# Expert pairs of the picking stretch in split form, thirteen instead of eleven

**Trace summary.** How to read it: one execution, slowest core, us unless ns; L and a number is a source line. 1 busy time by engine, 2 the same in 40 slices (tenths; PEclk the granted TensorE clock), 3 DMA queues, 4 the chain that set the end, 5 groups by cost and what they waited for, 6 DMA issues and landing times. The chain is left out here.

```text
span 2891.8 us, 44593 instructions
## 1 busy us (share of the span) xinstructions
PE 2459.7 (85%) x18264; PEld 2376.0 (82%) x18264; DVE 1906.0 (66%) x3002; ACT 1087.7 (38%) x1510; POOL 193.6 (7%) x143
## 2 busy tenths in 40 slices
PE   2747999899999997769998999999994843696997
PEld 2747889899999997759897999999994843595997
DVE  5857977576666665758976675555554999454665
ACT  2404133444444443433133444444443321343443
POOL 0000056000000000000164000000000000000000
PEclk7878999999999998889999999999997965798998
DMA  6353533686666664314533775555553300251552
GB/s 248 116 204 111 180 104 110 197 299 226 231 227 226 226 233 149 102 58 152 163 109 109 248 254 183 182 181 181 181 182 115 127 34 0 73 175 59 165 185 88
DMA packets 132617, 462.24 MB, mean 160 GB/s; under 512 B 14848, under 2 KB 15104, under 8 KB 131840
## 3 DMA queue, kind: packets, MB, share of 16 engines
q1 hardware_dynamic: 131760, 457.84, 47.2%
q10 hardware_dynamic: 720, 2.54, 0.2%
HBM read 447.21 MB, written 13.11 MB: 159 GB/s over the span
## 5 line engine op out<-in xcount | busy, mean ns | idle before, releaser
L297 PE MATMUL banks<-normed_hi,ring_hi 128*128 128x256 f32 x2416 | 699.8, 290 | 135.8 <-DVE normed_lo L336 135.2
L1233 DVE TENSOR_TENSOR ring_lo<-ring,ring_hi 128x1024 fp32r<-128x1024 f32 x424 | 519.0, 1225 | 367.3 <-ACT ring_hi L1192 367.3
L298 PE MATMUL banks<-normed_lo,ring_hi 128*128 128x256 f32 x2416 | 691.8, 286 | 0.0
L299 PE MATMUL banks<-normed_hi,ring_lo 128*128 128x256 f32 x2416 | 691.4, 286 | 0.0
L1192 ACT ACTIVATE ring_hi<-ring 128x1024 fp32r<-128x1024 f32 x424 | 447.1, 1055 | 440.0 <-PE banks L311 274.5
L309 PE MATMUL banks<-work_lo,ring_hi 128*128 128x256 f32 x2048 | 581.2, 284 | 24.7 <-DVE work_lo L1253 24.7
L297 PEld LDWEIGHTS banks<-normed_hi,ring_hi 128*128 128x128 f32 x2416 | 472.4, 196 | 140.9 <-DVE normed_lo L336 138.0
L310 PE MATMUL banks<-work_lo,ring_hi 128*128 128x256 f32 x2048 | 580.9, 284 | 0.0
L311 PE MATMUL banks<-work_lo,ring_lo 128*128 128x256 f32 x2048 | 580.7, 284 | 0.0
L298 PEld LDWEIGHTS banks<-normed_lo,ring_hi 128*128 128x128 f32 x2416 | 472.4, 196 | 0.8
L299 PEld LDWEIGHTS banks<-normed_hi,ring_lo 128*128 128x128 f32 x2416 | 472.2, 195 | 0.0
(11 more groups left out here) (308 smaller groups left out, 2696.9 us busy)
## 6 DMA issues: line engine op xcount, KB each, us to landing
ring<-wstream SPq DMA_DIRECT2D x736, 512.0 KB, 3.3
arena<-wstream SPq DMA_DIRECT2D x80, 512.0 KB, 4.6
spill<-one_hots SPq DMA_DIRECT2D x44, 256.0 KB, 4.2
pool_and_keys<-spill SPq DMA_DIRECT2D x16, 256.0 KB, 4.3
rstd<-spill SPq DMA_DIRECT2D x14, 256.0 KB, 4.0
routes<-spill SPq DMA_DIRECT2D x14, 256.0 KB, 4.2
residual<-xT SPq DMA_DIRECT2D x1, 1024.0 KB, 5.5
arena<-mixconst SPq DMA_DIRECT2D x2, 512.0 KB, 4.7
```

The source lines that it names most:

```text
L297: pe.matmul(dst, w_hi[:, o], hi[:, k, :], start=(k == 0), stop=False)
L298: pe.matmul(dst, w_hi[:, o], lo[:, k, :], start=False, stop=False)
L299: mm = pe.matmul(dst, w_lo[:, o], hi[:, k, :], start=False, stop=(k == KD - 1))
L1233: dve.tensor_tensor(RING_LO[:, i % SLOTS, :], RING[:, i % SLOTS, :], RING_HI[:, i % HIGHS, :].bitcast(F32), ALU.subtract).then_inc(S("spli ...
```

**Starting point.**

| what | us |
|---|---|
| time, median of 3 runs (lowest, highest) | 2892.47 (2886.74, 2894.74) |
| profiled execution, its own time | 2894.57 |
| its span | 2891.8 |
| PE busy | 2459.7 (85%) |
| DVE busy | 1906.0 (66%) |
| ACT busy | 1087.7 (38%) |
| POOL busy | 193.6 (7%) |
| picking stretch of the first layer, 289.5 to 365.7: PE, DVE, ACT, POOL busy | 76.2, 75.2, 11.1, 0.0 |
| end of ScalarE's last copy of key scores in the first layer | 290.34 |
| mean of one ScalarE copy of a unit to its high part (128x1024) | 1.05 |

**Computes.**

```python
v1, i1 = lax.top_k(s1, 16); v2, i2 = lax.top_k(s2, 16)
cand = v1[..., :, None] + v2[..., None, :]          # 16 x 16 per token and head
top, pos = lax.top_k(cand, 16)
gate = softmax(top)
act = gelu(einsum('td,thkd->thk', h, expert_u[eidx]))
y = einsum('thk,thkd->td', gate * act, expert_v[eidx])
```

**Patch.** Pairs 0 to 12 are multiplied in split form in the picking stretch. ScalarE makes the high parts in three of the four buffers of `ring_hi` (the fourth holds the staged gelus), GpSimd subtracts to make the low parts in place, and TensorE does three matmuls per block. 24 pairs are now done ahead: 13 in the picking stretch and, as before, 11 during the groups.

```diff
-AHEAD = 22
-AHEAD_PICK = 11
+AHEAD = 24
+AHEAD_PICK = 13
...
                                 u = S_EXP + 2 * p + e
+                                if p < AHEAD_PICK:
+                                    n, dst = 2 * p + e, PS[:, 6 + p % 2, e * T:(e + 1) * T]
+                                    pe.wait_ge(S("ahead_split"), n + 1)
+                                    for k in range(KD):
+                                        o = slice(k * P, (k + 1) * P)
+                                        pe.matmul(dst, RING_HI[:, n % 3, o], H_HI[:, k, :], start=(k == 0), stop=False)
+                                        pe.matmul(dst, RING_HI[:, n % 3, o], H_LO[:, k, :], start=False, stop=False)
+                                        mm = pe.matmul(dst, RING_LO[:, u % SLOTS, o], H_HI[:, k, :], start=False,
+                                                       stop=(k == KD - 1))
+                                        if k == KD - 1:
+                                            mm.then_inc(units_used, 1)
+                                        yield
+                                    continue
...
-                    for p in range(6):
+                    def ahead_high(n):
+
+                        if n < 2 * AHEAD_PICK:
+                            u = S_EXP + n
+                            arrived(sc, base, u)
+                            if n >= 3:
+                                sc.wait_ge(units_used, used(base, u - 3))
+                            act.mark(sc.activation(RING_HI[:, n % 3, :], RING[:, u % SLOTS, :], ACT.Copy), "ahead_high")
+
+                    def ahead_pair(p):
+
+                        ahead_high(2 * p + 3)
+                        ahead_high(2 * p + 4)
                         ahead_gelu(p)
+
+                    for n in range(3):
+                        ahead_high(n)
+                    for p in range(7):
+                        ahead_pair(p)
                     act.wait("centred", 1)
                     act(sc.activation(GT, GT, ACT.Exp), "gate_exp")
-                    for p in range(6, 9):
-                        ahead_gelu(p)
+                    for p in range(7, 11):
+                        ahead_pair(p)
                     by_tile(0, SEL[:, 0, :])
-                    for p in range(9, AHEAD_PICK):
-                        ahead_gelu(p)
+                    for p in range(11, AHEAD_PICK):
+                        ahead_pair(p)
...
                 @block.gpsimd
                 def _(pool):
+                    for n in range(2 * AHEAD_PICK):
+                        u = S_EXP + n
+                        pool.wait_ge(S("ahead_high"), n + 1)
+                        pool.tensor_tensor(RING_LO[:, u % SLOTS, :], RING[:, u % SLOTS, :],
+                                           RING_HI[:, n % 3, :].bitcast(F32), ALU.subtract).then_inc(S("ahead_split"), 1)
```

**Estimate beforehand.** VectorE and TensorE were taken to finish the picking together, TensorE alone to bound the expert stage. Per layer +4 +11 -1.2 +0.4, about +14, against -11 gave +3; two layers +6, 2898 us, range 2874 to 2918.

**After the run.** The edit cost 0.87% of the run time.

The changed kernel takes 2917.35 us (median of 4 runs, 2912.98 to 2919.42) against 2892.39 us before: ratio 1.0087, 95% interval 1.0068 to 1.0106, so it is slower by about 25 us. Its profiled execution took 2918.05 us, its span is 2916.1 us.

What follows compares the result with a forecast made beforehand.

Steps and rivals of the forecast that it cites:

- Bounds: Picking stretch: VectorE and TensorE finish together, 365.89 and 365.68; expert stage later: TensorE alone, 240 of 240 us.
- Gain: Expert stage: two pairs per layer leave it, 48 matmuls or 5.76 us each, 11.5 us, say 11 net.
- Later start of TensorE: Start of the picking stretch: ScalarE copy, then GpSimd subtraction, make TensorE start about 4 us later.
- Price of one subtraction of GpSimd: Split in the picking stretch: estimated at twice the 1.04 us of 512 columns, 2.08 us.
- Exclusion: Picking stretch: GpSimd and VectorE exclude each other on two-input operations, stalling 1.5 us once, 5 per pair, 11 in all.
- VectorE's own delay: Picking stretch: VectorE itself waits about 8 us, which TensorE's delay covers.
- the sum: Per layer: +4 +11 -1.2 +0.4, about +14 against -11, so +3; two layers +6, or 2898 us.
- no difference to speak of: Whole kernel: predicted 2898 us; chance of a time within 0.3% was 0.35.
- the longer serial end: End of the picking stretch: a serial end costing +0.4 us per layer.
- thirteen split pairs are less work than eleven plain ones: TensorE in the picking stretch: 74.9 us against 76.1, counted as -1.2 us per layer.
- The other way to slower: Picking: GpSimd also alternates with VectorE's single-input searches, 4.1 us a subtraction, +31 against -11 per layer, 2932 us; slower: 0.33.

**Why the prediction came out as it did.**

The main cause of the measured slowdown is that GpSimd's subtraction of the low parts and VectorE's operations with two inputs from SBUF shut each other out, and TensorE waits for the subtractions. With the low parts copied by ScalarE instead (nothing subtracted), the same thirteen split pairs took 2876.56 us in place of 2917.35; with GpSimd kept and one input of only four picking operations moved to PSUM, 2884.23 us, the picking stretch of the layer 13.7 us shorter (the kernel before took 2890.44 us on the chip of these two). Point by point:

- Bounds: the readings that VectorE and TensorE end together in the picking stretch before the change (365.89 and 365.68 us), and that TensorE alone bounds the expert stage, were right. TensorE still has 240 of 240 us there.
- Gain: forecast 11 us per layer for two pairs taken out of the expert stage; measured 11.0 (766.2 to 755.2 us from the first one-hot to the end of the layer).
- Later start of TensorE, whose first unit now waits for a copy and a subtraction: forecast about 4 us, measured 4.07.
- Price of one subtraction of GpSimd, estimated at 2.08 us from a 512-column multiply of 1.04 us: measured 2.40, so the estimate was 13% low. VectorE does the same subtraction in 1.22 us. The Trainium skill, GPSIMD Engine Reference, section 4.1 Engine selection, has GpSimd about twice as slow on two-input elementwise work; 2.40 against 1.22 agrees.
- Exclusion: the forecast had GpSimd and VectorE shut each other out on two-input operations and TensorE stall for 11 us by it, 1.5 at the single long operation and 5 at each of two pairs; measured 12.39 (2.11, then 2.20 + 3.45, then 1.18 + 3.45). VectorE's own delay was forecast at 8 us and was 12.7 (365.89 to 378.56). The two long products make only 4.1 of it; some 8 come from four small operations of 0.29 to 0.42 us that waited too (2.47, 2.39, 2.55 and 1.93 us), among them a bitwise and (tensor_scalar) and a cast, each with one input. As forecast, TensorE's delay covered it, ending last by some 9 us. The Trainium skill, SBUF — State Buffer, section Who interferes with whom, calls this an exclusive lock, held for the whole instruction, between a GpSimd instruction that reads SBUF and a VectorE instruction with two SBUF inputs, and names casts and tensor_scalar as others that can take it; the traces agree (a cast of 0.29 us took 2.55), and the run with one input from PSUM, where the long operations kept 4.42 us and GpSimd 2.42, shows the condition on the inputs.
- The step that failed is the sum, "about +14 against -11, so +3": measured +22.1 against -11.0, so +11.1 per layer, and "no difference to speak of" was a slowdown of 0.87%. The time lies inside the stated range (2874 to 2918) by 0.65 us, which is luck, as the sum stood at 2898. What the sum left out is TensorE's clock. Of the 22.1 us, 4.1 are the start, 12.4 the stalls, 0.4 the longer serial end from TensorE's last pair to the first one-hot (the forecast's figure), less 1.2 because thirteen split pairs are less work than eleven plain ones (also the forecast's); 6.4 are left. TensorE's rows show 5.5 of them: behind the waits of 4.07, 3.45 and 3.45 us, 15, 13 and 24 matmuls came 0.213 us apart instead of 0.12 (1.4, 1.2 and 2.2 us), and about 0.2 us more went at the first matmul of each. The granted clock there was 0.57 over 4 us, 0.92 over 21 and 0.86 over 25.
- How much of that counts: with the waits filled by matmuls that nobody reads, the clock stayed at 1.00 and the kernel took 2908.18 us, the stretch 3.3 us shorter per layer. So somewhat more than half of the 5.5 us of clock was on the path that ends last. The rest brought nothing: GpSimd then ran nine subtractions without a break in 37.70 us for 21.6 us of work, and TensorE waited for them.
- The other way to slower, that GpSimd alternates also with VectorE's single-input searches (2932 us), did not happen: from the end of the sum of the candidate scores to the next two-input operation, a stretch of such searches, VectorE took 29.96 us with GpSimd subtracting (306.93 to 336.89) and 29.95 us where ScalarE copied the low parts instead (306.83 to 336.78), and GpSimd kept 2.40 us per subtraction.
- The number of pairs was not at fault: thirteen plain pairs took 2897.10 us, the stretch 13.8 us longer and the rest 12.1 shorter than before.

What stays open: where the last 0.9 of the 6.4 us went. A way to make true low parts without GpSimd and without more work on VectorE was not tried.

**What to carry to other kernels.**

An engine that looks idle is not free if its instructions and those of the busiest one shut each other out: before moving work to GpSimd, count VectorE's operations with two SBUF inputs in the same stretch, and its small casts, and price both the wait and the turn-taking; where an input can lie in PSUM, the wait can go, as it did here. A chain that feeds TensorE with little slack can cost twice, once by the wait and once by the lower clock behind it, so a sum of waits should carry a term for the clock. Filling waits with idle matmuls brings the clock back, but only up to the next bound, here GpSimd.

**What the runs showed of the hardware.**

- One 4096-column operation of VectorE with one input in PSUM takes 4.42 us, as with both in SBUF (4.43), and lets GpSimd run at 2.42 us beside it.
- Where VectorE's two-input operations follow each other within 0.05 us, one subtraction of GpSimd still gets in between: the second took 6.45 us for 4.42 of work.
- The lower clock does not set in only at the end of a wait. In the run in which ScalarE copied the low parts TensorE began after 2.58 us of idle time with matmuls 0.12 us apart, and went over to the slower pace 1.3 us later; its timeline (start us, length us):

```profile
292.81 0.39 PE L943 MATMUL banks<-normed_hi,ring_hi 128*128 128x256 f32 x1 [2.58 <-ACT ring_lo L1029]
293.03 0.28 PE L944 MATMUL banks<-normed_lo,ring_hi 128*128 128x256 f32 x1
...
294.22 0.40 PE L945 MATMUL banks<-normed_hi,ring_lo 128*128 128x256 f32 x1
```

- In the changed kernel, waits of 2.11 and 2.20 us at 309 and 349 us were not followed by a lower clock: 1.00 in the row from 298 to 342 us above and in this one:

```profile
343.00:353.00 10.00, 7.10 (x58) 6.69 (x56) 9.97 (x2) 4.51 (x5) 10.00 (x2) 1.00 0.52 161
```
